# The first quarter's gates beside 24 expert tiles instead of 16, and which expert tiles are split

## The chip, the cores and the metric

The program runs on one core of a Trainium2 chip. The core has five engines with instruction queues of their own: TensorE (PE in the rows; PEld is its weight load), VectorE (DVE), ScalarE (ACT), GpSimd (POOL) and SyncE (SP, which here only issues transfers). They meet through semaphores alone. The metric is the device time of one execution in microseconds; three runs of the kernel before lie between 2783.1 and 2783.36 us, with a median of 2783.11 us.

## What is computed

Two layers of a small trunk over 384 tokens (128 context, 256 latent) of width 1024. Layer 0 mixes tokens by a recurrent scan and a gated block, layer 1 by a convolution; that part of the program is not touched. Each layer then has the expert block, which takes most of the time:

```python
def _peer(h, l, p):
    wq = p['w_query'][l]; sk = p['sub_keys'][l]
    eu = p['expert_u'][l]; ev = p['expert_v'][l]          # 16384 x 1024 each
    def block(xb):
        q = (xb @ wq).reshape(P, PEER_HEADS, 2, D_HALF)
        s = jnp.einsum('phcd,ckd->phck', q, sk)
        sv, si = lax.top_k(s, PEER_TOPK)
        cand = (sv[:, :, 0, :, None] + sv[:, :, 1, None, :]).reshape(P, PEER_HEADS, PEER_TOPK * PEER_TOPK)
        cidx = ...
        fv, fi = lax.top_k(cand, PEER_TOPK)
        eidx = jnp.take_along_axis(cidx, fi, axis=-1)
        gate = jax.nn.softmax(fv, axis=-1)
        act = jax.nn.gelu(jnp.einsum('phkd,pd->phk', eu[eidx], xb), approximate=False)
        return jnp.einsum('phk,phkd->pd', gate * act, ev[eidx])
```

## The kernel before

**Tiles.** For the 256 latent tokens the kernel does not gather experts: it multiplies by all of them. Each layer has 272 tiles of 128x1024 (512 KB): 16 query tiles (q), 128 tiles of expert_u, 128 of expert_v. They are numbered e = 0 to 271 in the order in which TensorE uses them. The 32 expert columns of a quarter (JQ = 32 tiles) are handled together: u tiles give activations (GELU on ScalarE), then the quarter's gates are multiplied in, then the v tiles use the result. The 128 context tokens do gather: 128 rows of u and 128 of v, one gather of 128x1024 per slot, issued by GpSimd and used one after the other on VectorE (`take_row`).

**Split and whole tiles.** A split tile is rounded by ScalarE (`round_tile`), the rounding's rest is computed by GpSimd (kind P) or by VectorE (kind D, `rest`), and TensorE makes 24 short products (`product`) for a u tile, 12 for a v tile. A whole tile (kind N) goes to TensorE as it landed: `whole_product` for u, `whole_values` for v. `KIND` has the letter of every tile.

**Slots and loads.** Tiles land in a ring of four slots. A slot of a split tile is free once its rest is computed; a slot of a whole tile only once TensorE has used it (`tile_free`). SyncE issues the loads in the order `LOAD_ORDER`, which sorts them by `place_free` of the slot's last user: e + 1 for a whole tile, e - 2.5 for a split one. The queue is in order, so a load that waits holds up all loads behind it. `RESTS_AT` says after which tile's other work VectorE computes which rest: two tiles ahead where the slot's last user was whole, four ahead otherwise.

**Order of one layer.** START is the first part: 16 q tiles and 48 u tiles, all of kind P (e = 0 to 63). Beside it VectorE finds the top 16 keys of every head, the top 16 pairs and the route numbers (`peer_dve` up to `routes`). At ROUTED (e = 61) TensorE waits for the semaphore `route` and transposes the routes. Then come the PHASES, loops of four tiles each. The first of them (e = 64 to 79) has 16 whole u tiles and two gate groups for each. A gate group is one step of eight tokens: VectorE makes one-hot tiles (`hots`: hot_i, hot_j, two hot_g), TensorE multiplies them (`tokens`, 16 short products), VectorE multiplies the result into the activations (`gate`). 32 groups make a quarter. The second phase (e = 80 to 143) pairs v tiles of quarter 0 with u tiles of quarter 2 in the pattern v u v u of kinds D D N D, two gate groups and five gathered rows for each four tiles; at its start ScalarE and VectorE prepare the coefficients of the first v tile (`coef_hi`, `coef_lo`). All engines run their own queue in order, and ScalarE's queue has GELU and `round_tile` of the tile four ahead in turn.

Of the kernel before, what the change touches and what calls it, by code (L numbers as in the profile page):

```python
# [42 lines left out]
RING = 4  # L43
# [3 lines left out]
JQ = NK // QT  # L47
TL = T_LAT
# [74 lines left out]
U_START = JQ + JQ // 2  # L123
START = [("q", j) for j in range(16)] + [("u", j) for j in range(U_START)]
N_START = len(START)
ROUTED = N_START - 3


class Phase:
# [16 lines left out]
KIND = "P" * N_START + "".join(p.kind * p.bodies for p in PHASES)
# [138 lines left out]
def build_trunk(nc, x_t, small_d, mixer_d, w_tiles, e_u, e_v, u_rows, v_rows, y_t, s_new):  # L285
    ctx = ExitStack()
    with ctx:
# [233 lines left out]
        gq = bt_  # L521
# [182 lines left out]
        def _(pool):  # L704
# [8 lines left out]
            def rests(l):  # L713
# [26 lines left out]
                for e in range(1, N_START):  # L740
                    rest(e)
# [30 lines left out]
        def _(act):  # L772
# [168 lines left out]
            def peer_act(l):  # L941
# [41 lines left out]
                for at, stage in enumerate(PHASES):  # L983
# [46 lines left out]
                    with act.Fori(0, stage.bodies - 1) as it:  # L1030
                        body(it, False)
# [56 lines left out]
        def _(pe):  # L1088
# [335 lines left out]
            def peer_pe(l):  # L1424
# [39 lines left out]
                for e, (kind, j) in enumerate(START):  # L1464
                    rest_ready(e, "P")
# [181 lines left out]
        def _(dve):  # L1647
# [287 lines left out]
            def peer_dve(l):  # L1935
# [135 lines left out]
                for at, stage in enumerate(PHASES):  # L2071
# [6 lines left out]
                    for i in range(stage.bodies):  # L2078
                        for k in range(4):
# [10 lines left out]
                            if i == stage.bodies - 1 and k == 3 and stage.gq is not None:  # L2090
                                gate(g - 1)
# [171 lines left out]
```

## Time and profile before

| | |
|---|---|
| median of three runs | 2783.11 us |
| the profiled execution | 2784.59 us, of which its span is 2782.7 us |
| PE busy / DVE busy | 2531.5 us (91%) / 2204.3 us (79%) |
| POOL busy / ACT busy | 1149.2 us (41%) / 876.6 us (31%) |
| DMA | 641.96 MB, 231 GB/s on average |
| chain that ended last | PE 47%, DVE 39%, DMA 6%, issue 3% |
| layer 0: first part, gate phase, paired part from | about 571, 786, 885 us |
| layer 1: first part, gate phase, paired part from | about 1785, 1998, 2097 us |

Shares are averages over stages with different limits, so the stages are read one by one below. In a row of the timeline the first number is the start, the second the time until the end, both in microseconds; brackets at its end give the engine's idle time before it and who ended that.

### The profile page before, as it was taken

Reading aid. Unit: us, or ns where it says so; the run is one execution under the profiler, and the core shown is the slowest. Engines: PE = TensorE matmul, PEld = TensorE weight load, DVE = VectorE, ACT = ScalarE, POOL = GpSimd, SP = SyncE. Lnnn points to the kernel's source line nnn. Section 1 sums busy time; section 2 is a strip of 40 time slices with the busy share of each in tenths; the row PEclk is TensorE's granted clock in tenths of the full one; section 3 lists DMA queues with packets and bytes.
Section 4 is the critical chain, followed back from the end, with each engine's and each line's share of the span. In section 5 each row is a group of like instructions: output and inputs, shape, how many; then the busy total and the mean of one; then the engine's idle time right before and its main releaser. Section 6 shows DMA issues by size and latency. Waiting matters only on the chain.

```text
span 2782.7 us, 55108 instructions
## 1 busy us (share of the span) xinstructions
PE 2531.5 (91%) x21740; PEld 1998.6 (72%) x21740; DVE 2204.3 (79%) x4401; ACT 876.6 (31%) x1447; POOL 1149.2 (41%) x699
## 2 busy tenths in 40 slices
PE   6987989899987999999889998899988999998898
PEld 4935868489976777777557554699966777775565
DVE  1625252479997999999999795389997999999987
ACT  3322222144411333333223322444302333332233
POOL 3500000067953554566334100459733454564332
PEclk8967979999999999999999999999999999999999
DMA  6333221134566999999679324335677999997786
GB/s 260 124 136 123 101 86 64 62 112 156 175 236 218 360 358 339 359 349 360 236 251 383 136 69 152 106 115 183 211 241 294 354 362 335 352 358 279 249 323 262
DMA packets 177596, 641.96 MB, mean 231 GB/s; under 512 B 20512, under 2 KB 22560, under 8 KB 177184
## 3 DMA queue, kind: packets, MB, share of 16 engines
q1 hardware_dynamic: 103712, 371.41, 38.0%
q0 software_dynamic: 73728, 268.47, 26.4%
q8 instruction: 99, 1.62, 0.2%
q14 instruction: 57, 0.47, 0.0%
HBM read 637.96 MB, written 1.84 MB: 230 GB/s over the span
## 4 chain that ended last, share of the span: by engine, by line
PE 47%; DVE 39%; DMA 6%; issue 3%; ACT 2%; POOL 1%; SPq 1%; ACTq 0%; DVEq 0%
PE banks L1442 12%; PE banks L1512 9%; DVE split L2032 7%; DVE rows L2051 7%; PE banks L1125 5%; DVE picks L2058 5%; DVE hot_i L2003 4%; PE banks L1383 4%; PE banks L1521 4%; PE banks L1197 3%; DVE hot_g L2013 3%; DMA ring<-in_e_v 2%; DVE gated L2025 2%; DVE hot_j L2007 2%; DMA ring<-in_w_tiles 2%
## 5 line engine op out<-in xcount | busy, mean ns | idle before, releaser
L1442 PE MATMUL banks<-h_parts,split 128*128 128x256 f32 (+1 forms) x6144 | 824.7, 293 | 11.1 <-POOL h_parts L738 9.8
L1442 PEld LDWEIGHTS banks<-h_parts,split 128*128 128x128 f32 x6144 | 787.3, 191 | 15.3 <-issue 9.1
L721 POOL TENSOR_TENSOR split<-ring,split 128x1024 fp32r<-128x1024 f32 x128 | 341.4, 2685 | 704.4 <-ACT split L793 703.9
L731 POOL DMA_INDIRECT rows<-in_e_v,row_at x256 | 374.0, 1461 | 396.4 <-DVE picks L2058 364.7
L1512 PE MATMUL banks<-split,coef_parts 128*128 128x512 f32 x1920 | 483.4, 404 | 37.7 <-DVE coef_parts L2042 37.7
L731 POOL DMA_INDIRECT rows<-in_u_rows,row_at x256 | 348.9, 1363 | 402.3 <-DVE dots L2051 382.4
L793 ACT ACTIVATE split<-ring 128x1024 fp32r<-128x1024 f32 x416 | 436.0, 1049 | 80.2 <-DMA ring<-in_e_u 40.5
L1512 PEld LDWEIGHTS banks<-split,coef_parts 128*128 128x128 f32 x1920 | 361.0, 193 | 119.7 <-DVE coef_parts L2042 40.1
L2032 DVE TENSOR_TENSOR split<-ring,split 128x1024 fp32r<-128x1024 f32 x288 | 352.9, 1226 | 29.2 <-ACT split L793 28.6
L1521 PE MATMUL banks<-ring,coef_whole 128*128 128x512 f32 x768 | 348.3, 596 | 11.1 <-DMA ring<-in_e_v 11.0
L2058 DVE SCALAR_TENSOR_TENSOR picks<-rows,row_gate,picks 128x1024 f32<-128x1024 f32 x252 | 317.2, 1276 | 2.2 <-DMA rows<-in_e_v,row_at 2.2
L2051 DVE CUSTOM_DVE_ANT_0 rows<-rows,h_ctx 128x1024 f32<-128x1024 f32 x256 | 307.4, 1218 | 0.1
L1521 PEld LDWEIGHTS banks<-ring,coef_whole 128*128 128x128 f32 x768 | 139.6, 190 | 153.5 <-issue 145.4
L1504 PEld LDWEIGHTS banks<-hot_g,hot_i 128*128 128x128 f16 x4096 | 126.8, 96 | 166.8 <-DVE hot_g L2013 92.8
L1504 PE MATMUL banks<-hot_g,hot_i 128*128 128x32 f16 x4096 | 143.2, 177 | 75.9 <-DVE gated L2025 75.8
L1008 ACT ACTIVATE gated<-banks 128x256 f32 (+1 forms) x160 | 61.1, 383 | 455.7 <-PE banks L1442 328.6
L2003 DVE TENSOR_TENSOR hot_i<-iota_h,routes_t 128x1024 f16<-128x1024 f16 x256 | 175.3, 685 | 2.1 <-PE banks L1504 2.0
L990 ACT ACTIVATE coef_parts<-gated 128x256 fp32r (+1 forms) x160 | 65.9, 416 | 308.0 <-PE banks L1512 302.8
L1125 PE MATMUL banks<-h_sb,ring 128*128 128x384 f32 x416 | 140.0, 497 | 2.2 <-ACT h_sb L833 2.2
L2013 DVE TENSOR_TENSOR hot_g<-hot_j,gate_t 128x256 f16<-128x256 f16 x512 | 126.4, 288 | 8.7
L1125 PEld LDWEIGHTS banks<-h_sb,ring 128*128 128x128 f32 x416 | 80.8, 195 | 58.8 <-issue 5.0
L1450 PE MATMUL banks<-h_plain,ring 128*128 128x256 f32 x512 | 118.4, 384 | 0.0
(281 smaller groups left out, 2802.9 us busy)
## 6 DMA issues: line engine op xcount, KB each, us to landing
ring<-in_e_u SPq DMA_DIRECT2D x256, 512.0 KB, 5.5
ring<-in_e_v SPq DMA_DIRECT2D x256, 512.0 KB, 4.8
ring<-in_w_tiles SPq DMA_DIRECT2D x167, 512.0 KB, 4.4
arena<-in_w_tiles SPq DMA_DIRECT2D x9, 512.0 KB, 16.5
rows<-in_u_rows,row_at POOLq DMA_INDIRECT x256, 7.2
rows<-in_e_v,row_at POOLq DMA_INDIRECT x256, 6.2
smallm<-in_w_tiles SPq DMA_DIRECT2D x4, 512.0 KB, 9.0
x_sb<-in_x_t SPq DMA_DIRECT2D x2, 768.0 KB, 6.7
```

Source lines behind the costliest of these rows:

```text
L721: pool.tensor_tensor(split[:, (2 * p_ + 1) * D:(2 * p_ + 2) * D], ring[:, r * D:(r + 1) * D], split[:, 2 * p_ * D:(2 * p_ + 1) * D].bitcas ...
L731: pool.indirect_dma_start(row_slot(n), None, table, bass.IndirectOffsetOnAxis(ap=row_at[:, s:s + 1], axis=0))\
L793: act.activation(split[:, 2 * p_ * D:(2 * p_ + 1) * D], ring[:, r * D:(r + 1) * D], ACT.Copy)\
L1125: mm = pe.matmul(out, wt(n, c), rhs[c], start=(c == 0), stop=(c == DC - 1))
L1442: mm = pe.matmul(out, part(e, x, c * P, (c + 1) * P), hp4[:, y, c, t0:], start=(c == 0 and x == 0 and y == 0), stop=(c == DC - 1 and x == 1))
L1504: mm = pe.matmul(bank[(7, 4)[s % 2]][:, x * JQ:(x + 1) * JQ], oh_i[:, s % 2, x, :], oh_g[:, s % 2, x, y, :], start=(y == 0), stop=(y == 1))
L1512: mm = pe.matmul(bank[2 * b + hf][:, :], cp4[:, sl, x, b * P:(b + 1) * P], part(e, y, hf * 512, (hf + 1) * 512), start=False, stop=True, s ...
L1521: mm = pe.matmul(bank[2 * b + hf][:, :], coef_whole[:, sl * TL + b * P:sl * TL + (b + 1) * P], ring[:, r + hf * 512:r + (hf + 1) * 512], s ...
L2003: dve.tensor_tensor(pairs(oh_i[:, s]), pairs(iota_h[:, :].unsqueeze(1).to_broadcast([P, GRP, P])), routeT[:, 0, t].unsqueeze(2).to_broadca ...
L2032: dve.tensor_tensor(split[:, (2 * p_ + 1) * D:(2 * p_ + 2) * D], ring[:, r * D:(r + 1) * D], split[:, 2 * p_ * D:(2 * p_ + 1) * D].bitcast ...
L2051: dve.tensor_tensor_reduce(row_, row_, h_ctx[:, :], 1.0, 0.0, ALU.mult, ALU.add, dots[:, s:s + 1]).then_inc(row_used, 1)
L2058: dve.scalar_tensor_tensor(row_sum[:, s % 2], row_, row_gate[:, s:s + 1], row_sum[:, s % 2], ALU.mult, ALU.add).then_inc(row_used, 1)
```

## The change

U_START, the number of u tiles in START, falls from 48 to 40, so START has 56 tiles and ROUTED is 53. The last ten tiles of START (TAIL, e = 46 to 55) become whole. The gate phase of 16 whole tiles becomes three: 8 whole tiles with one gate group each, 12 whole tiles with 2, 1, 2, 1 groups, and 4 split tiles (kind D) with 2, 2, 1, 1 groups. The gathered rows beside them stay 24, and are spread as 2, 1, 2, 1, then one each, then none. g0 is the number of the phase's first group.

```diff
-U_START = JQ + JQ // 2
+U_START = JQ + JQ // 4
+TAIL = 10
 PHASES = (
-    Phase(64, 4, "uuuu", "NNNN", (2, 2, 2, 2), 1, 16, None, 0, (1, 2, 1, 2)),
-    Phase(80, 16, "vuvu", "DDND", (0, 1, 0, 1), 2, 0, 0, 1, (1, 1, 2, 1)),
+    Phase(56, 2, "uuuu", "NNNN", (1, 1, 1, 1), 1, 8, None, 0, 0, (2, 1, 2, 1)),
+    Phase(64, 3, "uuuu", "NNNN", (2, 1, 2, 1), 1, 16, None, 0, 8, (1, 1, 1, 1)),
+    Phase(76, 1, "uuuu", "DDDD", (2, 2, 1, 1), 1, 28, None, 0, 26, (0, 0, 0, 0)),
+    Phase(80, 16, "vuvu", "DDND", (0, 1, 0, 1), 2, 0, 0, 1, 0, (1, 1, 2, 1)),
...
-KIND = "P" * N_START + "".join(p.kind * p.bodies for p in PHASES)
+KIND = "P" * (N_START - TAIL) + "N" * TAIL + "".join(p.kind * p.bodies for p in PHASES)
...
-                for e in range(1, N_START):
+                for e in range(1, N_START - TAIL):
                     rest(e)
...
-                    rest_ready(e, "P")
+                    if KIND[e] == "P":
+                        rest_ready(e, "P")
+                    elif KIND[e - 1] == "P":
+                        pe.wait_ge(h_whole, 2 * l + 2)
...
-                        product(e, bank[(6, 5)[j % 2]][:, 0:TL], range(DC), T_CTX).then_inc(tile_used, 1)
+                        if KIND[e] == "P":
+                            product(e, bank[(6, 5)[j % 2]][:, 0:TL], range(DC), T_CTX).then_inc(tile_used, 1)
+                        else:
+                            pe.wait_ge(w_land[(N0 + e) % RING], 16 * ((N0 + e) // RING + 1))
+                            whole_product(e, bank[(6, 5)[j % 2]][:, 0:TL]).then_inc(tile_used, 1)
...
-                        g = M0 + stage.gq * JQ + s
+                        g = M0 + stage.gq * JQ + stage.g0 + s
```

SyncE's queue from START's u tiles to the paired part, before. A load that waits on tile_rest_ready_dve has a slot whose last tile was of kind D, one on split_tile_used a slot of a whole tile.

```order
L635 DMA ring<-in_e_u 128x1024 [waits tile_rest_ready_pool] x52
L635 DMA ring<-in_e_u 128x1024 [waits split_tile_used] x12
L635 DMA ring<-in_e_v 128x1024 [waits split_tile_used]
L635 DMA ring<-in_e_v 128x1024 [waits tile_rest_ready_dve]
L635 DMA ring<-in_e_u 128x1024 [waits split_tile_used]
L635 DMA ring<-in_e_u 128x1024 [waits tile_rest_ready_dve]
L635 DMA ring<-in_e_v 128x1024 [waits split_tile_used]
L635 DMA ring<-in_e_u 128x1024 [waits split_tile_used]
L635 DMA ring<-in_e_u 128x1024 [waits tile_rest_ready_dve]
```

The same stretch now:

```order
L638 DMA ring<-in_e_u 128x1024 [waits tile_rest_ready_pool] x34
L638 DMA ring<-in_e_u 128x1024 [waits split_tile_used] x27
L638 DMA ring<-in_e_v 128x1024 [waits tile_rest_ready_dve]
L638 DMA ring<-in_e_u 128x1024 [waits split_tile_used]
L638 DMA ring<-in_e_u 128x1024 [waits tile_rest_ready_dve]
L638 DMA ring<-in_e_u 128x1024 [waits split_tile_used]
L638 DMA ring<-in_e_v 128x1024 [waits tile_rest_ready_dve]
L638 DMA ring<-in_e_u 128x1024 [waits split_tile_used]
L638 DMA ring<-in_e_u 128x1024 [waits tile_rest_ready_dve]
```

Before, the loads after the runs are those of tiles 80, 84, 81, 85, 82, 83, 87. Now the run of 27 ends with tile 76, and behind it stand 80, 77, 81, 78, 82, 79, 83: the load of each of the tiles 77, 78, 79 stands behind one that waits for the rest of the tile before it.

VectorE at the end of the gate phase, before: the last group's work, the rest of tile 81 (L2032), the coefficients of tile 80 (L2042).

```order
L2051 ISA rows,dots<-rows,h_ctx 128x1024 [waits rows_landed3]
L2051 ISA dots 128x1
L2025 SCALAR_TENSOR_TENSOR gated<-banks,gated 128x32x8 [waits token_gate_product]
L2032 TENSOR_TENSOR split<-ring,split 128x1024 [waits tile_rounded]
L2042 TENSOR_TENSOR coef_parts<-gated,coef_parts 128x256 [waits coef_rounded]
```

VectorE now, at tiles 75 and 76: the rests of 77 and 78 (L2043) and between them the two groups of tile 76.

```order
L2062 ISA rows,dots<-rows,h_ctx 128x1024 [waits rows_landed3]
L2062 ISA dots 128x1
L2043 TENSOR_TENSOR split<-ring,split 128x1024 [waits tile_rounded]
L2014 TENSOR_TENSOR hot_i<-iota_h,routes_t 128x1024 [waits token_gate_product]
L2018 TENSOR_TENSOR hot_j<-iota_h,routes_t 128x256 [waits one_hots_ready]
L2024 TENSOR_TENSOR hot_g<-hot_j,gate_t 128x8x32 [waits one_hot_columns_ready]
L2024 TENSOR_TENSOR hot_g<-hot_j,gate_t 128x8x32
L2036 SCALAR_TENSOR_TENSOR gated<-banks,gated 128x32x8 [waits token_gate_product]
```

Gate groups now stand behind rests that wait for a tile just loaded; before, the only such rest with a group behind it was that of tile 80.

## Rows read from the trace of the kernel before

**Rows 1.** Stretches: bounds, length, then busy time (instructions) per engine, PEclk, DMA share, GB/s

```profile
core 0: us, PE busy (x) PEld busy (x) DVE busy (x) ACT busy (x) POOL busy (x), PEclk, DMA share, GB/s
786.00:872.00 86.00, 72.64 (x773) 62.59 (x773) 82.62 (x205) 6.69 (x16) 29.29 (x23) 1.00 0.72 243
872.00:885.00 13.00, 0.77 (x4) 0.25 (x2) 1.85 (x3) 3.27 (x6) 0.95 (x1) 0.64 0.59 202
950.00:1020.00 70.00, 69.96 (x550) 56.01 (x549) 68.69 (x130) 23.99 (x38) 39.00 (x28) 1.00 0.97 357
```

**Rows 2.** Timeline where the routes are handed over, layer 0, then layer 1

```profile
777.75 1.91 DVE L1988 SCALAR_TENSOR_TENSOR picks<-picks 128x384 f32<-128x384 f32 x1
779.71 0.88 PE L1490 MATMUL banks<-small,picks 128*128 128x128 f32 x6 [1.25 <-DVE picks L1988]
786.18 0.96 PE L1504 MATMUL banks<-hot_g,hot_i 128*128 128x32 f16 x32
...
1992.09 0.82 PE L1490 MATMUL banks<-small,picks 128*128 128x128 f32 x6
```

**Rows 3.** Lines of code: form, count, shortest/median/longest in ns, first and last start

```profile
L1967 DVE TENSOR_TENSOR gated<-iota_h,picks x12: 1224/3424/3444, 722.5 to 1973.6; 128x2048 f16<-128x2048 f16 x12
L1972 DVE TENSOR_TENSOR gated<-gated,picks x12: 3307/3370/3434, 729.2 to 1980.3; 128x2048 f16<-128x2048 f16 x12
L1983 DVE TENSOR_SCALAR row_at<-row_gate x2: 2314/2320/2327, 740.7 to 1952.2; 128x128 uint32<-128x128 f32 x2
L721 POOL TENSOR_TENSOR split<-ring,split x128: 2348/2406/4352, 557.6 to 1990.7; 128x1024 fp32r<-128x1024 f32 x128
```

**Rows 4.** Timeline of POOL, the end of the first part of layer 0

```profile
725.20 54.04 POOL L721 TENSOR_TENSOR split<-ring,split 128x1024 fp32r<-128x1024 f32 x18 [0.48 <-ACT split L793]
```

**Rows 5.** Chain that ended last: start, length, what (x instructions in a row)

```profile
1462.72 3.43 PE banks L1521 x8
...
1862.65 129.60 PE banks L1442 x1080
```

**Rows 6.** Timeline of PE in the gate phase: one tile, then groups, then the next tile

```profile
855.89 3.70 PE L1450 MATMUL banks<-h_plain,ring 128*128 128x256 f32 x16
859.42 0.55 PE L1504 MATMUL banks<-hot_g,hot_i 128*128 128x32 f16 x16
861.39 0.56 PE L1504 MATMUL banks<-hot_g,hot_i 128*128 128x32 f16 x16 [1.41 <-DVE gated L2025]
861.80 3.70 PE L1450 MATMUL banks<-h_plain,ring 128*128 128x256 f32 x16
```

**Rows 7.** Timeline of DVE in the gate phase: one group, then a gathered row

```profile
855.29 0.69 DVE L2003 TENSOR_TENSOR hot_i<-iota_h,routes_t 128x1024 f16<-128x1024 f16 x1
856.76 0.42 DVE L2025 SCALAR_TENSOR_TENSOR gated<-banks,gated 128x256 f32<-128x256 f32 x1
857.09 1.22 DVE L2051 CUSTOM_DVE_ANT_0 rows<-rows,h_ctx 128x1024 f32<-128x1024 f32 x1
```

**Rows 8.** Timeline from the last whole tiles to the paired part, layer 0, then layer 1

```profile
865.73 9.57 SPq L635 DMA_DIRECT2D ring<-in_e_u  x2
872.63 1.06 ACT L793 ACTIVATE split<-ring 128x1024 fp32r<-128x1024 f32 x1 [11.92 <-DMA ring<-in_e_u]
873.72 1.23 DVE L2032 TENSOR_TENSOR split<-ring,split 128x1024 fp32r<-128x1024 f32 x1 [2.20 <-ACT split L793]
...
884.37 0.42 DVE L2042 TENSOR_TENSOR coef_parts<-gated,coef_parts 128x256 fp32r<-128x256 f32 x1 [9.43 <-ACT coef_parts L990]
...
884.85 5.12 PE L1512 MATMUL banks<-split,coef_parts 128*128 128x512 f32 x12 [12.23 <-DVE coef_parts L2042]
...
890.56 0.42 DVE L2042 TENSOR_TENSOR coef_parts<-gated,coef_parts 128x256 fp32r<-128x256 f32 x1 [4.62 <-ACT coef_parts L990]
...
2096.63 5.10 PE L1512 MATMUL banks<-split,coef_parts 128*128 128x512 f32 x12 [11.72 <-DVE coef_parts L2042]
```

**Rows 9.** DMA issues between 600 and 700 us: count, size, median us to landing

```profile
ring<-in_e_u SPq DMA_DIRECT2D x24, 512.0 KB, 3.8
```

**Rows 10.** Timeline at the change to the next paired part of layer 0

```profile
1101.41 4.42 PE L1512 MATMUL banks<-split,coef_parts 128*128 128x512 f32 x12 [3.07 <-DVE coef_parts L2042]
```

More of the change, by code:

```diff
@@ L126, with __init__ @@
 ROUTED = N_START - 3
+TAIL = 10
 class Phase:
-    def __init__(self, first, bodies, what, kind, gates, uq, u0, vq, gq, rows):
+    def __init__(self, first, bodies, what, kind, gates, uq, u0, vq, gq, g0, rows):
         self.first, self.bodies, self.what, self.kind, self.gates = first, bodies, what, kind, gates
-        self.uq, self.u0, self.vq, self.gq, self.rows = uq, u0, vq, gq, rows
+        self.uq, self.u0, self.vq, self.gq, self.g0, self.rows = uq, u0, vq, gq, g0, rows
         self.n_u, self.n_v, self.n_g = what.count("u"), what.count("v"), sum(gates)
 PHASES = (
-    Phase(64, 4, "uuuu", "NNNN", (2, 2, 2, 2), 1, 16, None, 0, (1, 2, 1, 2)),
-    Phase(80, 16, "vuvu", "DDND", (0, 1, 0, 1), 2, 0, 0, 1, (1, 1, 2, 1)),
-    Phase(144, 16, "vuvu", "DDND", (0, 1, 0, 1), 3, 0, 1, 2, (1, 1, 2, 1)),
-    Phase(208, 8, "vvvv", "DDND", (1, 1, 1, 1), None, 0, 2, 3, (1, 1, 1, 1)),
-    Phase(240, 8, "vvvv", "DDND", (0, 0, 0, 0), None, 0, 3, None, (1, 1, 2, 1)),
+    Phase(56, 2, "uuuu", "NNNN", (1, 1, 1, 1), 1, 8, None, 0, 0, (2, 1, 2, 1)),
+    Phase(64, 3, "uuuu", "NNNN", (2, 1, 2, 1), 1, 16, None, 0, 8, (1, 1, 1, 1)),
+    Phase(76, 1, "uuuu", "DDDD", (2, 2, 1, 1), 1, 28, None, 0, 26, (0, 0, 0, 0)),
+    Phase(80, 16, "vuvu", "DDND", (0, 1, 0, 1), 2, 0, 0, 1, 0, (1, 1, 2, 1)),
+    Phase(144, 16, "vuvu", "DDND", (0, 1, 0, 1), 3, 0, 1, 2, 0, (1, 1, 2, 1)),
+    Phase(208, 8, "vvvv", "DDND", (1, 1, 1, 1), None, 0, 2, 3, 0, (1, 1, 1, 1)),
+    Phase(240, 8, "vvvv", "DDND", (0, 0, 0, 0), None, 0, 3, None, 0, (1, 1, 2, 1)),
 )
-KIND = "P" * N_START + "".join(p.kind * p.bodies for p in PHASES)
+KIND = "P" * (N_START - TAIL) + "N" * TAIL + "".join(p.kind * p.bodies for p in PHASES)
 N_U = NK
@@ L1029, in peer_act @@
                         dots_gelu(1, FIRST_DOTS, SLOTS)
-                    with act.Fori(0, stage.bodies - 1) as it:
-                        body(it, False)
+                    if stage.bodies > 1:
+                        with act.Fori(0, stage.bodies - 1) as it:
+                            body(it, False)
                     body(stage.bodies - 1, True)
@@ L2089, in peer_dve @@
                                 row += 1
-                            if i == stage.bodies - 1 and k == 3 and stage.gq is not None:
+                            if i == stage.bodies - 1 and k == 3 and stage.gq is not None and g % JQ == 0:
                                 gate(g - 1)
```

## The prediction

> **What bounds the kernel now.** The page's busy shares mix stages, so I read the stages of one layer one by one: the table of stretches first, then the timeline at their seams. The changed stretch has three pieces.
>
> First part (571 to 786 us in layer 0): TensorE bound. In layer 1 45 tiles follow each other in 129.60 us, 2.88 each [rows 5]. Beside it VectorE finds the routes, and it is only just in time: in layer 0 TensorE waits 1.25 us for them, in layer 1 not at all [rows 2].
>
> Gate phase (786 to 872): VectorE bound, busy 82.62 of 86.00 us, while TensorE has 72.64 [rows 1]. One group costs VectorE 1.47 us for the one-hots and 0.33 for the gate (distances of starts), a gathered row 1.22 [rows 7]; TensorE waits 1.41 us before the second group of a tile [rows 6].
>
> Seam (872 to 885): nearly nothing runs, TensorE 0.77 of 13.00 us [rows 1]. The chain is a load issued at 865.73, landed at 872.63 and rounded, its rest on VectorE at 873.72, a second load cycle behind it, then the coefficients at 884.37; TensorE starts tile 80 at 884.85 after 12.23 us of waiting [rows 8]. Behind it the paired part runs with VectorE at 68.69 of 70.00 us and DMA at 0.97 [rows 1], so whatever is won or lost before it stays to the end as it is.
>
> **START, removed and made whole.** Eight split u tiles leave it, ten become whole. A whole u tile has the columns of the 8 f32 products in the row of 3.43 us [rows 5], so I take 3.43 against 2.88 for a split one. TensorE got to the routes at 779.71 - 1.25 = 778.46 after tile 61; now it gets there after tile 53, with 46 to 53 whole: 16 x 2.88 = 46.1 out, 8 x 3.43 = 27.4 in, 18.7 us earlier, at 759.8 (layer 1: 1992.1 - 18.7 = 1973.4 [rows 2]).
>
> That is a gain only if the routes are there. With VectorE's old times they come at 777.75 + 1.91 = 779.66 [rows 2], 19.9 us late. But those times hold waits for GpSimd. L1967 takes 1.22 us at its shortest and 3.42 in the middle; L1972, with as many elements, never less than 3.31 [rows 3]; all that while GpSimd makes rests of 2.41 us back to back, the last 18 from 725.20 on [rows 4]. These 18 are tiles 46 to 63, none of which GpSimd splits any more. So behind 725 us VectorE is alone: six L1972 and at least three L1967 save 2.15 and 2.2 us each (12.9 + 6.6), L1983, which has a sixteenth of the elements, at least 2.32 - 1.22 = 1.1, L1988 (1.91 for 384 columns) at least 0.7. That is 21.3 us: routes at about 758.4, 1.4 us before TensorE. No row shows L1972 with GpSimd idle; its price lies between 1.22 and 3.37, and I take 1.22, since 3.37 is 2.41 plus about one microsecond. The five gathers that GpSimd then issues early have no user for 25 us.
>
> The Trainium skill (SBUF — State Buffer, Who interferes with whom) says that a VectorE instruction with two SBUF inputs and a GpSimd instruction that reads SBUF share a port pair, and that the later one blocks until the earlier has ended. L1967 agrees (3.42 against 1.22); for L1972 no run here shows it. By that rule the whole wait goes.
>
> Behind the routes come two tiles, now whole: the 786.18 - 779.71 = 6.47 us to the first group [rows 2] become 7.6. The gate phases start at 759.8 + 7.6 = 767.4 and at 1973.4 + 7.6 = 1981.0.
>
> **Whole tiles beside fewer groups.** From a whole tile to the next group's products is 859.42 - 855.89 = 3.53 us, a group takes TensorE 861.80 - 861.39 = 0.41 [rows 6]: 3.94 us with one group, 4.35 with two. VectorE has 1.80 per group and 1.22 per row: 3.63 per tile on average in the phase from 56, 3.92 in that from 64, below TensorE's 3.94 and 4.15. So TensorE sets the pace: tiles 56 to 72 cost 8 x 3.94 + 5 x 4.35 + 4 x 3.94 = 69.0 us, and tile 72 ends at 836.4 and 2050.0. To this I add 1.5 us per layer for transfers: 8 tiles and 12 gathers of 0.524 MB in 31.5 us are 333 GB/s, against 357 where DMA is at 0.97 [rows 1]. Bounds 0 (nothing there can be gained, a whole tile does not wait for its landing before) and 4; a landing has three tiles' time, some 11 us.
>
> **The seam, moved to tile 76.** Tile 76 is loaded when whole tile 72 has been used, and the rests of 76, 77, 78, 79 each hold up the next load, since SyncE's queue has 80, 77, 81, 78, 82, 79, 83 in a row, the first of each pair waiting for a rest. Count from the end of tile 72. Rest of 76: its place on VectorE is behind the groups and the row of tile 74, done at about 8.8 (tile 73's 3.94, 0.55 of products, 1.47 + 0.33 + 1.22, the rest's 1.23). Then a cycle each: 0.4 to the issue behind the paired load, landing, 873.72 + 1.23 - 872.63 = 2.3 for rounding and rest. Landing was 6.9 with a second tile and a gather on the way [rows 8], 3.8 with a tile alone [rows 9]; I take 6.9 for 77, and 4.9 for 78 and 79, beside which no gather runs. Rests at 8.8, 18.4, 26.0, 33.6. What is queued behind a waiting rest on VectorE are the groups of the next tile, for which TensorE waits (tile 76 until about 20, tile 77 until 28); ScalarE stands in `round_tile` with the next GELU behind it.
>
> After the rest of 79: GELU, rounding of 80, GELU, rounding of 81 on ScalarE (2 x 0.38 + 2 x 1.06), rests of 80 and 81, the last one-hots and a gate: 38.3. TensorE: group and tile 79, 0.4 + 2.9, plus 1.0 for a lower clock (below): 42.6. GELU, rounding of 83, its rest, coefficient to TensorE (884.37 to 884.85): 0.4 + 1.1 + 1.2 + 0.5. Tile 80 starts 45.8 us after tile 72; with landings of 3.8 throughout it would be 40.5, with 6.9 throughout 49.8.
>
> **Sum.** Tile 80 starts at 836.4 + 45.8 = 882.2 against 884.85 in layer 0 (-2.6), at 2095.8 against 2096.63 in layer 1 (-0.8) [rows 8]. Then, per layer, VectorE enters the paired part with the rest of 83 already made (-1.2), and tile 80 runs faster: 5.12 us after 12.23 idle, 4.42 after 3.07 [rows 8, 10] (-0.7). Transfers: +1.5. Together -3.4 - 3.8 + 3.0 = -4.2 us. Against the profiled execution's 2784.6 that is 2780.4; the median of the runs stands 1.5 below that execution, so 2779.
>
> TensorE's granted clock in the seam was 0.64 of 2.4 GHz, that is, part of it at 1.2 [rows 1], after the wait. The Trainium skill (TensorE: Matmul & The Clock Gate, Why this matters for your kernels) says that idle gaps bring the clock down, which speaks against the change: it makes five gaps of one. By that rule every tile from 76 to 80 would pay; only 79 and 80 lie on the chain above, so the sum stands with 1.0 and the 4.42.
>
> **The rivals.**
> Short cycles: tiles land in about 3.8 us each, so the seam takes 40.5 and not 45.8. For it: the gathers stop at tile 75, DMA is only 0.59 busy in the old seam [rows 1]. Against it: two loads are issued at once. -4.2 - 10.6 = -14.8: 2768, and 2765 where no transfer is late in the phase from 56.
> Long cycles: 6.9 us throughout, and the phase from 56 starves for transfers (+4): -4.2 + 8.0 + 5.0 = +9: 2792.
> Routes late (the slower side): VectorE keeps its times behind 725 us, since GpSimd's gathers or something else hold it up. It decides once less than 19.9 us are saved in layer 0; with nothing saved TensorE waits 19.9 us there and as much as 18.7 in layer 1, +38: 2817; with half of that 2798. Against it: one-hots (L2003) run beside gathers with the usual 0.69 us [rows 7].
> That VectorE goes on to bound the gate phase (the change not doing what it says): 32 groups and 24 rows are 57.6 + 29.3 = 86.9 us, against 115 from tile 56 to tile 80 here. It cannot, except behind the rests counted above.
>
> **How the numbers follow.** A measurement of this kernel tells 0.2% (5.6 us) from no change. Forecast with its own spread, 2772 to 2786: 0.52, a third of it beyond 0.2% faster. Short cycles: 0.24, faster. Long cycles: 0.14, half of it beyond 0.2% slower. Routes late: 0.10. Faster 0.17 + 0.24 = 0.41, slower 0.07 + 0.10 = 0.17, the rest 0.42. Range: 2766 to 2792, which leaves out most of the routes' case and the ends of the two others.
>
> **What would show it.** Right: L1972 near 1.2 us late in the first part, no wait of TensorE at the routes; tiles 56 to 72 at 3.94 and 4.35 us; waits of TensorE at 76 and 77 for one-hots behind L2043; rests of 76 to 79 some 8 to 10 us apart; tile 80 near 882 and 2096. Wrong: a wait of TensorE for L1999 at the routes, waits of whole tiles for landings, or rests less than 7 us apart.

## The result: 0.57% faster, over three times the gain that was summed

The changed kernel takes 2766.48 us against 2781.09 us, a ratio of 0.9943 (95% interval 0.9932 to 0.9954); measured again, 2769.23 us and 0.9946 (0.993 to 0.9962). 2779 was forecast, with "no change" as the likeliest outcome (0.42, against 0.41 for faster). The time lies inside the range given, by half a microsecond, but outside the 2772 to 2786 that the sum was given as its own spread.

In one profile of either kernel 7 of the 15.7 us between them lay outside the expert blocks, in stretches whose code is the same, so I took four profiles of each. In the table, "first product" is the start of the second tile's products in a layer's first part; the paired parts run from tile 80 to the layer's first transposed output; the head is all before the first product of layer 0. Mean and spread in us:

| stretch | before | after | difference |
|---|---|---|---|
| head, up to the first product of layer 0 | 571.4 (566.8 to 573.5) | 565.8 (560.8 to 570.1) | -5.5 |
| layer 0, first product to tile 80 | 311.6 (310.5 to 312.8) | 307.6 (307.3 to 307.9) | -4.0 |
| layer 0, paired parts | 667.8 (666.2 to 669.4) | 665.2 (664.5 to 666.3) | -2.6 |
| between the layers | 232.4 (232.1 to 233.1) | 231.1 (230.0 to 232.5) | -1.3 |
| layer 1, first product to tile 80 | 311.2 (310.8 to 312.2) | 308.9 (308.0 to 309.4) | -2.3 |
| layer 1, paired parts | 669.0 (668.0 to 670.7) | 669.1 (667.8 to 670.3) | +0.1 |
| behind that | 18.2 | 17.6 | -0.6 |
| span | 2781.6 | 2765.3 | -16.3 |

So the changed stretches and what follows them in the layer give 8.8 us. The head, which the change doesn't touch, gives 5.5 more, and the stretches between the layers and behind them 1.9. Both parts were wrong in the forecast: the first by size, the second was not thought of.

All rows of the changed kernel below are from its first profile. There the head is 3.1 us shorter than in the profile of before, so I add 3.1 to a time of layer 0 to put it beside a forecast time.

Lines of code in the routing, count, shortest/median/longest in ns, and first and last start (the same operations as in [rows 3]):

```profile
L1983 DVE TENSOR_TENSOR gated<-gated,picks x12: 1215/1222/1226, 723.8 to 1946.8; 128x2048 f16<-128x2048 f16 x12
L1994 DVE TENSOR_SCALAR row_at<-row_gate x2: 226/226/226, 731.0 to 1933.9; 128x128 uint32<-128x128 f32 x2
```

Timeline from the routes to the first groups, VectorE and TensorE (compare [rows 2]; start, length, engine, line, what, then idle time before it and what ended it):

```profile
750.72 0.56 DVE L1999 SCALAR_TENSOR_TENSOR picks<-picks 128x384 f32<-128x384 f32 x1
756.76 0.82 PE L1501 MATMUL banks<-small,picks 128*128 128x128 f32 x6
758.85 0.42 DVE L2005 TENSOR_TENSOR hot_i<-banks,gate_t 128x256 f32<-128x256 f32 x1 [7.57 <-ACT gate_t L977]
764.33 0.56 PE L1515 MATMUL banks<-hot_g,hot_i 128*128 128x32 f16 x16
764.73 3.70 PE L1454 MATMUL banks<-h_plain,ring 128*128 128x256 f32 x16
768.27 0.55 PE L1515 MATMUL banks<-hot_g,hot_i 128*128 128x32 f16 x16
```

The operation that never took less than 3.31 us takes 1.22 in all its twelve places. The routes are there 5.5 us before TensorE, which has no idle time in front of its transposes; now VectorE is the one that waits. Stretches (columns as in [rows 1]): tiles 56 to 72, the seam, a paired part:

```profile
core 0: us, PE busy (x) PEld busy (x) DVE busy (x) ACT busy (x) POOL busy (x), PEclk, DMA share, GB/s
767.00:833.00 66.00, 66.00 (x598) 57.80 (x597) 57.27 (x139) 6.13 (x16) 20.53 (x20) 1.00 0.83 287
833.00:876.00 43.00, 30.78 (x311) 27.76 (x309) 29.08 (x65) 10.18 (x17) 4.77 (x4) 0.88 0.51 172
940.00:1010.00 70.00, 69.39 (x540) 54.89 (x538) 69.25 (x130) 23.71 (x38) 40.04 (x28) 1.00 0.98 363
```

In the gate phase TensorE is busy in all 66 us and VectorE in 57; before it was 72.64 and 82.62 of 86. The seam is now where time is lost: TensorE is idle for 12 of its 43 us. Its timeline, load queue (SPq), ScalarE, VectorE, TensorE:

```profile
842.40 9.65 SPq L638 DMA_DIRECT2D ring<-in_e_u  x3
848.91 1.06 ACT L796 ACTIVATE split<-ring 128x1024 fp32r<-128x1024 f32 x1 [10.81 <-DMA ring<-in_e_u]
850.00 1.23 DVE L2043 TENSOR_TENSOR split<-ring,split 128x1024 fp32r<-128x1024 f32 x1 [5.07 <-ACT split L796]
853.07 0.61 PE L1515 MATMUL banks<-hot_g,hot_i 128*128 128x32 f16 x16 [6.99 <-DVE gated L2036]
853.52 5.37 PE L1446 MATMUL banks<-h_parts,split 128*128 128x256 f32 x24
...
855.80 1.06 ACT L796 ACTIVATE split<-ring 128x1024 fp32r<-128x1024 f32 x1 [5.55 <-DMA ring<-in_e_u]
856.88 1.23 DVE L2043 TENSOR_TENSOR split<-ring,split 128x1024 fp32r<-128x1024 f32 x1 [2.08 <-ACT split L796]
858.51 7.46 SPq L638 DMA_DIRECT2D ring<-in_e_u  x2
859.96 0.56 PE L1515 MATMUL banks<-hot_g,hot_i 128*128 128x32 f16 x16 [0.66 <-DVE gated L2036]
...
863.30 1.06 ACT L796 ACTIVATE split<-ring 128x1024 fp32r<-128x1024 f32 x1 [6.18 <-DMA ring<-in_e_u]
864.39 3.66 DVE L2043 TENSOR_TENSOR split<-ring,split 128x1024 fp32r<-128x1024 f32 x3 [2.71 <-ACT split L796]
864.68 3.13 PE L1446 MATMUL banks<-h_parts,split 128*128 128x256 f32 x24 [0.79 <-ACT gated L1011]
869.90 0.56 PE L1515 MATMUL banks<-hot_g,hot_i 128*128 128x32 f16 x16 [2.09 <-DVE gated L2036]
...
876.44 3.06 PE L1523 MATMUL banks<-split,coef_parts 128*128 128x512 f32 x12 [2.13 <-DVE coef_parts L2053]
```

The load of tile 77 is issued at 842.40 and rounded from 848.91, 6.5 us later; that of tile 79 at 858.51 and 863.30, 4.8 us. VectorE waits for each, and the next tile's groups stand behind it: TensorE's waits of 6.99, 0.66, 0.79, 2.09 and 2.13 us are 12.7 together, as much as the one of 12.23 before [rows 8].

### The profile page after: what moved, and what is told of

Read it like the earlier page. It is cut to its first block, busy times and chain, and to the rows that moved or that the text cites. A ratio compares the mean times of both kernels' runs of the same rounds, so it can differ in the third digit from the quotient of the medians.

```text
span 2767.0 us, 54570 instructions
## 1 busy us (share of the span) xinstructions
PE 2548.1 (92%) x21516; PEld 2006.5 (73%) x21516; DVE 2166.2 (78%) x4409; ACT 849.9 (31%) x1419; POOL 1040.0 (38%) x663
## 3 DMA queue, kind: packets, MB, share of 16 engines
q8 instruction: 100, 1.64, 0.2%
## 4 chain that ended last, share of the span: by engine, by line
PE 55%; DVE 32%; DMA 5%; issue 3%; ACT 2%; POOL 1%; SPq 1%; ACTq 0%; DVEq 0%
PE banks L1446 13%; PE banks L1523 8%; DVE split L2043 8%; PE banks L1454 7%; DVE rows L2062 6%; PE banks L1129 5%; DVE picks L2069 5%; PE banks L1387 4%; DVE hot_i L2014 3%; PE banks L1532 3%; PE banks L1201 3%; DVE hot_g L2024 2%; DVE gated L2036 2%; DMA ring<-in_w_tiles 2%; DMA ring<-in_e_v 2%
## 5 line engine op out<-in xcount | busy, mean ns | idle before, releaser
L1446 PE MATMUL banks<-h_parts,split 128*128 128x256 f32 (+1 forms) x5472 | 752.6, 296 | 11.8 <-POOL h_parts L741 9.5
L1446 PEld LDWEIGHTS banks<-h_parts,split 128*128 128x128 f32 x5472 | 714.1, 193 | 16.2 <-issue 9.1
L724 POOL TENSOR_TENSOR split<-ring,split 128x1024 fp32r<-128x1024 f32 x92 | 233.6, 2551 | 697.9 <-ACT split L796 697.4
L796 ACT ACTIVATE split<-ring 128x1024 fp32r<-128x1024 f32 x388 | 406.5, 1049 | 82.2 <-DMA ring<-in_e_u 51.0
L2043 DVE TENSOR_TENSOR split<-ring,split 128x1024 fp32r<-128x1024 f32 x296 | 363.0, 1226 | 53.0 <-ACT split L796 51.9
L2062 DVE CUSTOM_DVE_ANT_0 rows<-rows,h_ctx 128x1024 f32<-128x1024 f32 x256 | 308.0, 1218 | 0.1
L1454 PE MATMUL banks<-h_plain,ring 128*128 128x256 f32 x960 | 217.7, 382 | 0.0
L1011 ACT ACTIVATE gated<-banks 128x256 f32 (+1 forms) x176 | 67.4, 383 | 467.2 <-PE banks L1446 342.3
L1454 PEld LDWEIGHTS banks<-h_plain,ring 128*128 128x128 f32 x960 | 178.8, 190 | 22.5
L993 ACT ACTIVATE coef_parts<-gated 128x256 fp32r (+1 forms) x160 | 65.9, 416 | 311.2 <-PE banks L1523 306.2
```

The costliest lines, as they stand in the source:

```text
L796: act.activation(split[:, 2 * p_ * D:(2 * p_ + 1) * D], ring[:, r * D:(r + 1) * D], ACT.Copy)\
L1446: mm = pe.matmul(out, part(e, x, c * P, (c + 1) * P), hp4[:, y, c, t0:], start=(c == 0 and x == 0 and y == 0), stop=(c == DC - 1 and x == 1))
L1454: mm = pe.matmul(out, ring[:, r + c * P:r + (c + 1) * P], h_lat[:, :, c, :], start=(c == 0), stop=(c == DC - 1))
L2043: dve.tensor_tensor(split[:, (2 * p_ + 1) * D:(2 * p_ + 2) * D], ring[:, r * D:(r + 1) * D], split[:, 2 * p_ * D:(2 * p_ + 1) * D].bitcast ...
L2062: dve.tensor_tensor_reduce(row_, row_, h_ctx[:, :], 1.0, 0.0, ALU.mult, ALU.add, dots[:, s:s + 1]).then_inc(row_used, 1)
```

## Experiments

Each kernel was timed beside the kernel before on the same chip; the ratio is to that kernel. To compare variants with each other I also use the stretches of the table above, which scatter less than whole runs.

**The changed kernel and the kernel before, again.**

> The changed kernel once more, for a second profile. Theory A (all of the gain lies between the start of the first part and tile 80, and my sum was off only in its sizes: no transfer is late, the cycles of the seam are shorter, tile 80 runs at 3.1 and not 4.4 us): from the second product of the first part to tile 80 about 7 us less than before in each layer, every stretch of unchanged code within 2 us of before, the median near 2766. Theory B (part of the gain lies in stretches whose code is the same, as the one pair of profiles suggests: 7 of its 15.7 us): the stretch from tile 80 to the layer's end and the one between the layers are again some 2 to 3 us shorter than before.

> The kernel before once more, for a second profile of it. Theory A (the seven us of the first pair of profiles that lie in unchanged code are spread between profiles): from the second product of the first part to tile 80 again 311 to 313 us in both layers; the head, the part between the layers and the paired parts differ from the first profile by up to 5, 3 and 3 us. Theory B (part of the gain lies in unchanged code): the part between the layers is again 233 us and the paired part of layer 0 again 668, against 230 to 232.5 and 664.5 to 665 with the change.

2769.23 us and 2783.99 us (ratio 1.0006, interval 0.999 to 1.0021). The changed stretches repeated: 307.3 and 308.0 against 311.5 and 311.2 us. Neither theory held as stated. The changed stretches gave 4 and 3 us, not 7; the paired part of layer 0 is shorter with the change in both profiles (665.2 and 664.5 against 667.9 and 669.4), as theory B has it, but the part between the layers is not in the second (232.5 against 232.3). The heads differ by more than expected, so two more profiles of each followed:

> The kernel before, a third profile, to see whether the unchanged stretches explain what the changed ones leave over (medians say about 15 us, the changed stretches of two profiles each say 9 to 10). Theory A (chance): the head (all before the second product of the first part) lies anywhere between 562 and 577 us, as in the ten profiles so far, and its mean over four profiles comes within 4 us of that of the changed kernel. Theory B (the change moves the head as well): the head is again 567 us or more, 4 to 6 us above that of the changed kernel on average.

> The changed kernel, a third profile. From the second product of the first part to tile 80 307 to 309 us in both layers, the paired parts 664 to 666 and 669 to 671. Theory A: the head lies anywhere between 562 and 577 us. Theory B: it stays near 569.

> The kernel before, a fourth profile; as for the third: the changed stretches 311 to 313 us each; theory A a head between 562 and 577 us, theory B one of 567 us or more.

> The changed kernel, a fourth profile; as for the third: the changed stretches 307 to 309 us each; theory A a head between 562 and 577 us, theory B one near 569.

The heads are 573.0 and 573.5 us for the kernel before, 563.4 and 560.8 for the changed one. Over four profiles the means differ by 5.5 us, which is theory B's size, though the last two lie far below the 569 that it named for the changed kernel. Each kernel's heads scatter by 7 to 9 us and the two ranges overlap (566.8 before, 569.0 and 570.1 after), so these eight profiles alone do not settle it. The last experiment comes back to it.

**Undo the whole tail of the first part.**

```diff
-TAIL = 10
+TAIL = 0
```

> The changed kernel, but the last ten tiles of the first part are split again, so GpSimd makes ten more rests beside the routing. Theory A (VectorE is held up by GpSimd's rests): VectorE's one-hots and masks take 3.3 us again until about 750 us, the routes come some 10 to 20 us after TensorE, which gets there 4 to 5 us earlier and waits 10 us or more; against the changed kernel +5 to +15 us per layer, so about 2776 to 2796. Rival (VectorE's times had another cause, the rests do not matter): no wait at the routes, 0.55 us less for each of ten tiles and both layers, 11 us less than the changed kernel: about 2755.

2788.19 us, ratio 1.0023 (1.001 to 1.0037): slower than before, 19 us above the changed kernel. GpSimd's last rests and its first gather, VectorE's operation and its end of the routes, and TensorE:

```profile
738.91 9.47 POOL L724 TENSOR_TENSOR split<-ring,split 128x1024 fp32r<-128x1024 f32 x3 [0.54 <-ACT split L796]
739.49 6.66 DVE L1983 TENSOR_TENSOR gated<-gated,picks 128x2048 f16<-128x2048 f16 x2
...
748.55 1.09 POOL L734 DMA_INDIRECT rows<-in_u_rows,row_at  x1 [0.17 <-issue]
...
753.09 2.36 DVE L1983 TENSOR_TENSOR gated<-gated,picks 128x2048 f16<-128x2048 f16 x2
...
760.93 0.56 DVE L1999 SCALAR_TENSOR_TENSOR picks<-picks 128x384 f32<-128x384 f32 x1
761.54 1.54 PE L1501 MATMUL banks<-small,picks 128*128 128x128 f32 x6 [14.15 <-DVE picks L1999]
```

GpSimd's last rest ends at 748.4 here. The same operation takes 3.3 us before that moment and 1.2 behind it, where GpSimd's gathers run, and TensorE waits 14.15 us for the routes in each layer. Without the whole tail the change is a loss. My expectation of 10 to 20 us of lateness held; the time lies in its range.

**Only the whole tail, in the kernel before.** Tiles 46 to 63 whole, groups and seam as before.

> The kernel before with one part of the change alone: tiles 46 to 63 of its first part are whole, so that GpSimd makes no rests behind tile 45; the groups stay beside 16 tiles. Theory A (GpSimd's rests held VectorE up): the operation on 2048 elements that took 3.31 us or more takes 1.2, the routes come near 758, TensorE reaches them 8.8 us later than before, near 787, with no wait. VectorE still bounds the gate phase, so the early routes gain nothing: 18 tiles x 0.55 = 9.9 us more per layer, less 1.25 us of waiting in layer 0 and up to 2 of groups made early: 2793 to 2800. Rival (VectorE's times have another cause): the operation stays at 3.3 us and the routes at about 780; the time is the same, the trace tells.

2800.19 us, ratio 1.0054 (1.0034 to 1.0073). The operation, and where VectorE goes on with the routes:

```profile
L1981 DVE TENSOR_TENSOR gated<-gated,picks x12: 1216/1222/1226, 731.9 to 1972.6; 128x2048 f16<-128x2048 f16 x12
```

```profile
753.34 4.48 DVE L1985 TENSOR_REDUCE picks<-gated 128x128 f32<-128x2048 f16 x2
777.70 0.55 DVE L1995 TENSOR_REDUCE picks<-picks 128x24 f32<-128x384 f32 x1 [19.88 <-ACT picks L971]
...
792.45 0.82 PE L1499 MATMUL banks<-small,picks 128*128 128x128 f32 x6
```

VectorE is done at 757.8 and then stands 19.88 us until ScalarE makes the exponentials, whose place in ScalarE's order is eight tiles before the first part's end. Nothing needs the routes before 792. The early routes gain nothing and the whole tiles cost 17.7 us, at the upper end of what was expected. Together with the run above it shows that the two halves of the change pay only together.

**The old seam in the changed kernel.** Tiles 76 to 79 whole:

```diff
-    Phase(56, 2, "uuuu", "NNNN", (1, 1, 1, 1), 1, 8, None, 0, 0, (2, 1, 2, 1)),
-    Phase(64, 3, "uuuu", "NNNN", (2, 1, 2, 1), 1, 16, None, 0, 8, (1, 1, 1, 1)),
-    Phase(76, 1, "uuuu", "DDDD", (2, 2, 1, 1), 1, 28, None, 0, 26, (0, 0, 0, 0)),
+    Phase(56, 2, "uuuu", "NNNN", (1, 1, 1, 1), 1, 8, None, 0, 0, (1, 1, 1, 1)),
+    Phase(64, 4, "uuuu", "NNNN", (2, 1, 2, 1), 1, 16, None, 0, 8, (1, 1, 1, 1)),
```

> The changed kernel, but tiles 76 to 79 are whole again and the groups are spread over all 24 tiles (1 a tile, then 2 and 1 in turn; 1 row a tile), so that the old seam stands in front of tile 80 again. Theory A (moving the seam hardly pays; the gain is that the groups no longer bound the gate phase): tiles 56 to 79 take 16 x 3.94 + 8 x 4.35 = 97.8 us, then 13 us of seam, 110.8 against 112.1 with the moved seam; tile 80 takes 2 us longer and the rest of tile 83 1.2 more: about +2 us per layer, 2768 to 2773. Rival (the moved seam is the gain): +7 us or more per layer, the time of before, about 2780.

2772.06 us, ratio 0.996 (0.9947 to 0.9974). TensorE waits once, for 13.6 us:

```profile
878.08 5.49 PE L1522 MATMUL banks<-split,coef_parts 128*128 128x512 f32 x12 [13.59 <-DVE coef_parts L2052]
```

First product to tile 80 takes 307.7 and 307.2 us, against 307.6 and 308.9 with the moved seam. So splitting tiles 76 to 79 brings tile 80 no earlier, as theory A had it. What it gives is small: the medians of the two kernels on this chip differ by 2.8 us, and their intervals overlap. If it is real it comes behind tile 80, where the one profile of this kernel takes 4.7 us more than the changed kernel's mean; that was not shown further.

**Loads in another order.** The first table below went into the changed kernel, the second into the two kernels with the old seam, the kernel before and the kernel just shown. `place_free` asks `SEAM` first.

```diff
+SEAM = {76: 75.5, 77: 76.5, 78: 76.7, 79: 76.9}
...
+SEAM = {80: 80.2, 81: 80.3}
```

The first makes the order of loads 76 77 78 80 79 81 82 83, where it was 76 80 77 81 78 82 79 83. The second makes it 80 81 82 83 84 85, where it was 80 84 81 85 82 83.

> The changed kernel with another order of loads at the seam: 76, 77, 78, 80, 79, 81, 82, 83 in place of 76, 80, 77, 81, 78, 82, 79, 83. Theory A (the seam is a chain of load cycles, because each load of 77 to 79 stands on SyncE's queue behind one that waits for a rest): the rests of 76 to 79 come 3 to 5 us apart, TensorE has no wait over 2 us at tiles 76 to 78, tile 80 starts some 30 us after tile 72's end and not 43 to 45: 10 to 14 us per layer less than the changed kernel, about 2738 to 2746. Rival (VectorE with six groups and eight rests, 10.8 + 9.8 us, or the transfers hold up the seam): tile 80 stays 38 us or more behind tile 72, less than 10 us gained in all: 2756 to 2766.

> The kernel before with loads 80 to 83 in a row and 84, 85 behind them, in place of 80, 84, 81, 85, 82, 83. Theory A (the old seam is a chain of load cycles too, each behind a load that waits for a rest): 81 and 82 land while tiles 78 and 79 still run, 83 is issued when tile 79 has been used, near 872 in place of 876 us, tile 80 starts 4 to 6 us earlier in each layer: 2770 to 2775. Rival (VectorE's groups, not the loads, set the seam's end): within 3 us of before.

> The changed kernel with tiles 76 to 79 whole (groups over 24 tiles, 1 a tile, then 2 and 1) and loads 80 to 83 in a row ahead of 84 and 85. Theory A (the order of loads is worth some 4 to 5 us per layer at the old seam, and 10 at the moved one, which lets VectorE and ScalarE make their rests beside products): 2762 to 2765, some 14 us more than with split tiles 76 to 79 and the loads in order. Rival (split or whole does not matter once the loads are in order): 2749, like that kernel.

In this order the three kernels take 2748.94 us (ratio 0.9879, interval 0.9864 to 0.9894), 2766.76 us (0.9932, 0.9909 to 0.9955) and 2749.66 us (0.9894, 0.9872 to 0.9915). TensorE in front of tile 80, in the same order:

```profile
841.49 0.58 PE L1520 MATMUL banks<-hot_g,hot_i 128*128 128x32 f16 x16 [1.83 <-DVE gated L2041]
841.91 4.58 PE L1451 MATMUL banks<-h_parts,split 128*128 128x256 f32 x24
...
854.74 0.56 PE L1520 MATMUL banks<-hot_g,hot_i 128*128 128x32 f16 x16 [1.10 <-DVE gated L2041]
...
861.28 4.61 PE L1528 MATMUL banks<-split,coef_parts 128*128 128x512 f32 x12 [2.13 <-DVE coef_parts L2058]
```

```profile
879.05 4.59 PE L1517 MATMUL banks<-split,coef_parts 128*128 128x512 f32 x12 [4.39 <-DVE coef_parts L2047]
```

```profile
862.78 5.07 PE L1527 MATMUL banks<-split,coef_parts 128*128 128x512 f32 x12 [4.67 <-DVE coef_parts L2057]
```

Both seams are chains of load cycles, as supposed: with the loads that wait for a rest put behind the others, first product to tile 80 falls by 7 to 11 us per layer, with the split seam (307.6 to 298.7 in layer 0) as with the whole one (307.7 to 298.8, and 311.6 to 303.5 in the kernel before). The order of six loads per layer alone, in the kernel before, is worth as much as the whole change, and more than was expected of it (2770 to 2775). But my theory A was too large for the split seam (2738 to 2746 expected): tile 80 starts 34.4 us after tile 72's end, between theory and rival. For split against whole the rival was right: 2749 either way. The split seam keeps waits of 1.83, 1.10 and 2.13 us and, in layer 0, a slow tile 76 (4.58 us; 3.11 in layer 1); the whole one keeps a wait of 4.67.

**Two tiles split, two whole.** Kind NNDD for tiles 76 to 79, loads in the order in which slots come free:

```diff
-    Phase(76, 1, "uuuu", "DDDD", (2, 2, 1, 1), 1, 28, None, 0, 26, (0, 0, 0, 0)),
+    Phase(76, 1, "uuuu", "NNDD", (2, 2, 1, 1), 1, 28, None, 0, 26, (0, 0, 0, 0)),
...
+SEAM = {78: 77.3, 79: 78.3, 80: 78.6, 81: 79}
```

> The changed kernel with tiles 76 and 77 whole, 78 and 79 split, and the loads in the order in which their slots come free: 78, 79, 80, 82, 81, 83, then 84 and 85. With all four split and the loads in order TensorE still waits 1.8 us at tile 76, 1.1 at tile 79 and 2.1 at tile 80, and tile 76 takes 4.6 in place of 3.1 us; with none split it waits 4.7 at tile 80, which then takes 5.1. Theory A (a rest that is asked for where its load has landed costs nothing): no wait but 2.1 us at tile 80, 2 us per layer less than either: about 2745. Rival (another rest of the four or ScalarE's roundings come last): 2749 or more.

2739.28 us, ratio 0.9845 (0.9825 to 0.9866): the fastest of all by its median, and better than the 2745 expected. TensorE:

```profile
850.71 0.56 PE L1520 MATMUL banks<-hot_g,hot_i 128*128 128x32 f16 x16 [0.56 <-DVE gated L2041]
...
855.06 3.12 PE L1451 MATMUL banks<-h_parts,split 128*128 128x256 f32 x24
...
864.57 4.61 PE L1528 MATMUL banks<-split,coef_parts 128*128 128x512 f32 x12 [2.13 <-DVE coef_parts L2058]
```

Of the seam 0.56 and 2.13 us of waiting are left, and no slow tile in front of tile 80. First product to tile 80 takes 295.8 and 295.9 us, some 3 less than with the other two orders.

**The same work in another form of code.** The kernel before, in the text of the changed one (U_START 48 and TAIL 0 again), with its gate phase of four bodies written as three phases of the same tiles, groups and rows:

```diff
-    Phase(64, 4, "uuuu", "NNNN", (2, 2, 2, 2), 1, 16, None, 0, (1, 2, 1, 2)),
+    Phase(64, 1, "uuuu", "NNNN", (2, 2, 2, 2), 1, 16, None, 0, 0, (1, 2, 1, 2)),
+    Phase(68, 1, "uuuu", "NNNN", (2, 2, 2, 2), 1, 20, None, 0, 8, (1, 2, 1, 2)),
+    Phase(72, 2, "uuuu", "NNNN", (2, 2, 2, 2), 1, 24, None, 0, 16, (1, 2, 1, 2)),
```

> The kernel before, with the same work in the same order, but its gate phase of four bodies written as three phases (one, one and two bodies), which changes the code that loops and nothing else. Open is why the five kernels with the first part of 56 tiles lie some 5 us lower in the medians than their changed stretches account for, with heads of 561 to 570 us, while the three with 64 tiles do not, with heads of 567 to 577. Theory C (the form of the code that follows, the number of phases, shifts the head): head near 565, median near 2777. Theory D (it does not; what else differs with a first part of 64 tiles stays): head 567 to 577, median within 3 us of before.

2774.48 us, ratio 0.9977 (0.9963 to 0.9991), faster by 0.23% with no instruction of work moved. By its median this is theory C: theory D allowed 3 us, and 7.6 were measured. In its profile the changed stretches and paired parts sum to 1959.1 us, against 1959.6 for the kernel before, and the head is 566.4 us. That head alone would show nothing, since one of the four profiles of the kernel before has 566.8.

The next table sets the measured difference of each kernel's median to that of before (fifth column) beside the difference of these four stretches in its profile (fourth). What the stretches do not account for is left over:

| kernel | phases | head | four stretches | median | left over |
|---|---|---|---|---|---|
| whole tail only | 5 | 577.1 | +17.3 | +17.7 | +0.4 |
| before, loads in order | 5 | 575.6 | -14.7 | -15.7 | -1.0 |
| before, in seven phases | 7 | 566.4 | -0.5 | -7.6 | -7.1 |
| changed kernel (four profiles) | 7 | 565.8 | -8.8 | -14.6 | -5.8 |
| split tail | 7 | 564.1 | +11.6 | +6.1 | -5.5 |
| old seam | 6 | 570.4 | -5.7 | -10.1 | -4.4 |
| old seam, loads in order | 6 | 564.0 | -26.9 | -32.8 | -5.9 |
| moved seam, loads in order | 7 | 562.6 | -25.0 | -33.2 | -8.2 |
| two split, two whole | 7 | 568.7 | -31.8 | -42.8 | -11.0 |

Every kernel with more than five phases has 4 to 11 us left over, those with five have 1 us or less. (The last kernel's profile, with its head of 568.7, is of an execution 8 us slower than the median.) The heads agree: ten profiles of kernels with six or seven phases have 566.0 us on average (560.8 to 570.4), six with five phases 573.0 (566.8 to 577.1). Only the kernel before in seven phases separates the number of phases from the shorter first part, which all others with six or seven have too. So the form of the code alone moves the time; which part of that form does it was not tested.

## Why the prediction was wrong, point by point

**VectorE is held up by GpSimd's rests, and is free behind tile 45: right.** 3.37 to 1.22 us for the operation that was in doubt, so all of the wait went and none of it was its own. The Trainium skill (SBUF — State Buffer, Who interferes with whom) says that a VectorE instruction with two SBUF inputs and a GpSimd instruction that reads SBUF get in each other's way, and here a run agrees: with the tail split the operation changes from 3.3 to 1.2 us where GpSimd's rests end. On the clock of before the routes come at 754.4, 4 us earlier than the 758.4 forecast: L1994 and L1999 (L1983 and L1988 before) gained 2.1 and 1.4 us, where I had counted at least 1.1 and 0.7, and four of the operations of L1967, not three, came free (18.0 us for six before, 9.3 now).

**Start and pace of the gate phase: right to 0.1 us.** TensorE reaches the routes at 759.8 (756.76 + 3.1), the first group at 767.4; tiles 56 to 72 take 69.0 us in both layers (833.31 - 764.33 and 2036.05 - 1967.07).

**Transfers, +1.5 us per layer: did not come.** No tile from 56 to 72 waits for a landing in either layer. The rate itself was right: in the stretch of my sum DMA moved 326 GB/s at a share of 0.94, against the 333 forecast, and TensorE was busy throughout.

```profile
767.00:798.50 31.50, 31.50 (x272) 27.50 (x271) 25.69 (x61) 3.06 (x8) 11.43 (x11) 1.00 0.94 326
```

So 3.0 us of the forecast were charged for nothing.

**Seam: mechanism right, size off by 1 to 3 us.** Counted from the end of tile 72, the rests are done after 8.7, 17.9, 24.8 and 32.3 us, forecast 8.8, 18.4, 26.0, 33.6; tile 80 starts after 43.1 us in layer 0 and 44.8 in layer 1, forecast 45.8. Landings were 6.5 for tile 77, 4.2 for tile 78 and 4.8 for tile 79, not 6.9, 4.9 and 4.9. One of the six distances between rests, 6.9 us, falls just under the 7 that the prediction named as a sign of being wrong; the others are 7.2 to 9.2. The rival of short cycles (40.5, landings of 3.8) did not happen, although its total of 2768 is near the time measured. That the time lies inside the range is therefore luck: the range reaches down to 2766 because of that rival.

**Clock: wrong place.** I charged 1.0 us to tile 79, for which there was no row, and 4.42 us to tile 80. In layer 0 only tile 76 paid, behind 6.99 us of idle time (5.37 us against 3.1); tile 79 took 3.1 in all four profiles. In layer 1 tiles 77 and 79 paid as well in three of the four, behind 1.41 and 1.67 us in this one, and so the seam is longer there:

```profile
2063.15 4.60 PE L1446 MATMUL banks<-h_parts,split 128*128 128x256 f32 x24
2073.21 4.61 PE L1446 MATMUL banks<-h_parts,split 128*128 128x256 f32 x24
```

Tile 80, behind 2.13 us, takes 2.9 us to the next start in both layers of all four profiles, where before it was 4.2 to 5.3. The Trainium skill (TensorE: Matmul & The Clock Gate, Why this matters for your kernels) warns of idle gaps beyond a certain length, after which the clock falls, not of every gap. The trace agrees for the long one: tile 76 behind it took 4.2 us or more in all eight cases. The short ones went either way, so "every tile from 76 to 80 would pay" was too much.

**Behind tile 80: -1.9 us per layer were forecast,** and with the tile 80 that came it would be -3.3. Layer 0 shows -2.6, layer 1 +0.1. There the gain is given back somewhere in paired parts in which VectorE (69.25 of 70 us) and DMA (0.98) have no room; where was not traced.

**The steps that failed.** In the first pair of profiles the stretches up to tile 80 come out 6.7 us better than the sum (3.0 for the transfers, 3.7 for the seam of both layers), and the paired parts 2.2 us worse: 8.7 us gained where 4.2 were summed. That alone is 0.3% and already beyond "no change". The other step is the sum's own frame: it adds up the changed stretches and takes all else as it was in the profile of before. The head was not in the sum at all, and 5.5 us come from there, in front of the change; the stretches between and behind the expert blocks add 1.9. The same work in another form of code shows a gain of that size, 7.6 us, with no change to the work.

What stays open is how the form of later code can move the head. In the head TensorE runs a part of the time at the lower of its two clocks. Granted clock between 160 and 245 us of a kernel before and a changed one (columns as above), and the same instructions at its beginning:

```profile
160.00:245.00 85.00, 64.28 (x239) 29.48 (x238) 27.65 (x39) 21.38 (x26) 0.00 (x0) 0.56 0.49 174
```

```profile
160.00:245.00 85.00, 63.36 (x409) 31.16 (x407) 32.08 (x47) 21.39 (x26) 0.00 (x0) 0.66 0.49 181
```

```profile
164.09 1.64 PE L1224 MATMUL banks<-smallm 1*128 1x384 f32 x2
```

```profile
163.83 0.91 PE L1228 MATMUL banks<-smallm 1*128 1x384 f32 x2
```

The first and the third row are the third profile of before, the others the fourth of the changed kernel. Two products take 1.64 us in one and 0.91 in the other. Much of the head's scatter arises at the start of this stretch. The same 129 matmuls, from about 160 to about 200 us, take 36.3 to 43.7 us in the sixteen profiles, the longer the lower the granted clock (correlation -0.90), and 41.7 on average before against 38.2 after, 3.4 of the head's 5.5 us. But the number of phases does not decide it in a single execution: one profile of the kernel before has 37.3 us there, and the kernel with the old seam 43.5. What sets the clock there was not found.

## What to carry to other kernels

When an in-order queue holds a load that waits for a computed result, move behind it only what is needed later: here six loads per layer in another order were worth as much as the whole rearrangement of tiles and gates. Taking work off an engine that holds up another pays only if the time that becomes free is also used, as the two halves of this change show. And before explaining a gain of half a per cent, compare several profiles stretch by stretch, the untouched ones included.

## What the runs showed that was not expected

- The same work in the same order, with four loop bodies written as one, one and two, is 0.23% faster (interval 0.09 to 0.37). In the one profile of it, what is shorter is mainly the head, which comes before the code that differs.
- The head scatters by 16 us between profiles (560.8 to 577.1), the changed stretches of either kernel by 0.6 to 2.2 in four.
- After the same wait of 2.13 us tile 80 takes 2.9 us to the next start in some cases and 4.4 in others (changed kernel: 2.9 in all eight cases; moved seam with loads in order: 4.4 in both layers; two split, two whole: 4.5 in layer 0 and 2.9 in layer 1). The last gap alone does not tell the clock.
